# First eight projection tiles computed as chunks and weights land, levels placed between later tiles, and sixteen modulation rows moved beside the third mixer's output projection

### Which function is being tuned?

```python
def first_block(...):                      # 2 layers
    for l in range(DEPTH):
        mod = jax.nn.silu(c) @ w_ada[l] + b_ada[l]
        sh1, sc1, g1, sh2, sc2, g2 = jnp.split(mod[:, None, :], 6, axis=-1)
        h = rms_norm(x, norm_g[l, 0]) * (1.0 + sc1) + sh1
        parts = jnp.split(h @ w_in[l], split_idx, axis=-1)
        ...
        o_b = mixer_b(...)                 # gated linear recurrence: the "levels"
        mix = jnp.concatenate([o_a, o_b, o_c], axis=-1) @ w_out[l]
        x = x + g1 * mix
        h = rms_norm(x, norm_g[l, 1]) * (1.0 + sc2) + sh2
        x = x + g2 * conv_ffn(h, w_up[l], conv_w[l], conv_b[l], w_down[l])

def second_block(...):                     # layer 0: conv + forgetting attention, layer 1: sparse attention
    mods = jnp.einsum('bd,lde->lbe', jax.nn.silu(c), ada_w) + ada_b[:, None, :]
    for layer in range(DEPTH):
        sh1, sc1, g1, sh2, sc2, g2 = jnp.split(mods[layer], 6, axis=-1)
        h = modulate(rms_norm_2(x, norm_g[layer, 0]), sh1, sc1)
        y = conv_fox_mixer(...) if layer % 2 == 0 else nsa_mixer(...)
        x = x + g1[:, None, :] * y
        h = modulate(rms_norm_2(x, norm_g[layer, 1]), sh2, sc2)
        x = x + g2[:, None, :] * peer_ffn(...)
```

### Which lines change?

In the first layer the first eight units are computed in an order by chunk and unit (`start_tiles`): the modulation rows are loaded in pairs (shift and scale of one chunk) between the units, each chunk is modulated as soon as its pair is dotted, GpSimd multiplies by the inverse norm, and ScalarE scales and shifts. The four banks are cleared first by a matmul with zeros, and every later matmul adds to them. The levels of the first layer go behind or into the jobs 7 to 10 instead of 5 to 9, ScalarE decays each level's factors behind a later drain, and VectorE's clears and bounds stand behind the first two jobs. Four dots of the first layer go from the levels into the attention (ten there instead of six), and one reciprocal goes from the attention to the levels. In the second layer six more dots are done beside the up projection and six fewer beside the down projection. The third mixer's 16 dots go from its start to its output projection, 6, 5 and 5 ahead of the three residual adds; their loads come behind units 24 (four rows) and 32 (twelve rows) of that mixer's stream.

```diff
@@ -611,13 +611,16 @@
-ADA_TURNS = [[24] + [2] * FC + [8, 8, 8, 0], [0] + [2] * FC + [8, 8, 8, 0]]
-ADA_LEVELS, ADA_UNITS, ADA_OUT = [4, 0], [[0] * 6 + [1] * 6, [0] * NATT], [(5, 5, 4, 0), (0, 0, 0, 0)]
+ADA_TURNS = [[24] + [2] * FC + [8, 8, 8, 0], [0] + [2] * 16 + [3] * 6 + [6, 6, 6, 0]]
+ADA_LEVELS, ADA_UNITS, ADA_OUT = [4, 0], [[0] * 4 + [1] * 6 + [2] * 2, [0] * NATT], [(5, 5, 4, 0), (0, 0, 0, 0)]
 EARLY = 2 * DEPTH * ADA
-ADA_FOX = EARLY - 16 - sum(map(sum, ADA_TURNS))
+assert EARLY - 16 - sum(map(sum, ADA_TURNS)) == 16
...
 LAG = 2
+LEVELS_MID = [{9: (2,), 10: (3,)}, {}]
+LEVELS_AT = [{7: (0,), 8: (1,), 10: (4, 5)}, {5: (0,), 6: (1,), 7: (2,), 8: (3,), 9: (4, 5)}]
+ada_row = lambda n: n % 2 * DC + n // 2 if n < 2 * DC else n % ADA
@@ -645,6 +648,8 @@
     sp.dma_start(crow[:, 0], io["c_rows"][:, 0]).then_inc(sem("c_in"), 16)
+    sp.dma_start(xT[:, :, :], io["xT_in"]).then_inc(sem("x_in"), 16)
+    sp.dma_start(consts[:, 0:FIRST], io["consts"][:, 0:FIRST]).then_inc(sem("ones_in"), 16)
@@ -657,7 +662,7 @@
             arrived = sem(f"ada_first{n // 2}") if n < 16 else sem(f"ada_in{n % ADA_RING}")
-            sp.dma_start(ada_slot(n), io["ada"][n // ADA, n % ADA]).then_inc(arrived, 16)
+            sp.dma_start(ada_slot(n), io["ada"][n // ADA, ada_row(n)]).then_inc(arrived, 16)
@@ -666,29 +671,29 @@
-    load_ada(4)
-    sp.dma_start(xT[:, :, :], io["xT_in"]).then_inc(sem("x_in"), 16)
-    sp.dma_start(consts[:, 0:FIRST], io["consts"][:, 0:FIRST]).then_inc(sem("ones_in"), 16)
-    load_ada(12)
+    for c in range(DC):
+        load_ada(2)
+        if c < RING // 2:
+            for k in (2 * c, 2 * c + 1):
+                load_unit(io["stream_first"][k], k)
+    sp.dma_start(consts[:, FIRST:N_CONST], io["consts"][:, FIRST:]).then_inc(sem("consts_in"), 16)
...
         turns = iter(ADA_TURNS[l][1:])
-        for k in range(U_LAYER):
+        for k in range(0 if l else RING, U_LAYER):
             load_unit(io["stream_first"][l * U_LAYER + k], l * U_LAYER + k)
-            if l == 0 and k == 1:
-                sp.dma_start(consts[:, FIRST:N_CONST], io["consts"][:, FIRST:]).then_inc(sem("consts_in"), 16)
-            if l == 0 and k == RING - 1:
+            if l == 0 and k == RING + 1:
                 sp.dma_start(mixc, io["mixer_consts"]).then_inc(sem("mixc_in"), 16)
-            if l == 0 and k == RING:
+            if l == 0 and k == RING + 4:
                 sp.dma_start(crow[:, 1], io["c_rows"][:, 1]).then_inc(sem("c2_in"), 16)
-            if k == RING + 2:
+            if k == RING + 6:
...
                 load_ada(next(turns))
-            elif at >= U_UP + 10 and (at - U_UP) % 5 == 1:
+            elif at - U_UP in (8, 13, 18):
@@ -708,8 +713,8 @@
         load_unit(io["stream_fox"][k], B_FOX + k)
-        if k >= RING - 1:
-            load_ada(2)
+        if k in (U_FOX - DC - 1, U_FOX - 1):
+            load_ada(4 if k < U_FOX - 1 else EARLY)
@@ -824,6 +829,26 @@
+    def start_tiles():
+        b = [open_job("in", 0, k) for k in range(4)]
+        pe.wait_ge(sem("zero_set"), 1)
+        for bank in b:
+            mm(bank[:, :], zero[:, :], xT[:, 0:2])
+        steps = []
+        for n in range(RING):
+            steps += [(c, i) for c in range(n) for i in (2 * n, 2 * n + 1) if i < RING]
+            steps += [(n, i) for i in range(min(2 * n + 2, RING))]
+        for c, i in steps:
+            if c == 0:
+                pe.wait_ge(sem(f"unit_in{i}"), 16)
+            pe.wait_ge(sem("h_ready"), c + 1)
+            ins = nc.tensor.matmul(b[i // 2][:, i % 2 * T:(i % 2 + 1) * T], ring[:, i, c], hT[:, c],
+                                   start=False, stop=True, skip_group_check=True)
+            if c == DC - 1:
+                ins.then_inc(filled("in", 0, i // 2)[0] if i % 2 else sem("units_used"), 2 if i in (2, 4, 6) else 1)
+        state["unit"] = RING - 1
@@ -894,9 +919,10 @@
             norm_stat(0)
+            start_tiles()
             pe.wait_ge(sem("consts_in"), 16)
-        for k in range(4):
-            if l and not k:
+        for k in range(4 if l else 0):
+            if not k:
@@ -906,14 +932,16 @@
                 tile_nat(b, 0, None)
+                for n in LEVELS_MID[l].get(k, ()):
+                    level(l, n)
...
                 tile_T(b, 0, hT, None)
+                for n in LEVELS_MID[l].get(k, ()):
+                    level(l, n)
                 tile_T(b, 1, hT, filled("in", l, k)[0])
-            if k >= 5 and k < 10:
-                level(l, k - 5)
-            if k == 9:
-                level(l, 5)
+            for n in LEVELS_AT[l].get(k, ()):
+                level(l, n)
@@ -1289,7 +1317,12 @@
                 wait(sem("h_scaled"), 8 * o + c + 1)
-                shift(c, full, "h_ready")
+                if o:
+                    shift(c, full, "h_ready")
+                    continue
+                wait(sem("first_mods"), c + 1)
+                A(hT[:, c], hT[:, c], ACT.Identity, bias=mod[:, 0, 0, c:c + 1], scale=gscale[:, 0, 0, c:c + 1])\
+                    .then_inc(sem("h_ready"), 1)
@@ -1469,22 +1502,24 @@
-    wait(sem("lb_max"), 1)
-    A(lbt[:, 2:4], lbt[:, 2:4], ACT.Exp).then_inc(sem("lb_exp"), 1)
...
         if l == 0:
-            wait(sem("c2_in"), 16)
-            A(crow[:, 1], crow[:, 1], ACT.Silu).then_inc(sem("c_silu"), 1)
+            wait(sem("lb_max"), 1)
+            A(lbt[:, 2:4], lbt[:, 2:4], ACT.Exp).then_inc(sem("lb_exp"), 1)
...
             A(fk[:, 2 * k:2 * k + 2], fk[:, 2 * k:2 * k + 2], ACT.Exp).then_inc(sem("f_exp"), 1)
+        for k in (2, 3) if l == 0 else ():
+            drain(qB[:, 2 * k - 4:2 * k - 2], "in", l, k)
...
         A(C2, fk, ACT.Ln).then_inc(sem("logf"), 1)
-        drain(qB[:, 0:2], "in", l, 2)
-        drain(qB[:, 2:4], "in", l, 3)
+        for k in (2, 3) if l else ():
+            drain(qB[:, 2 * k - 4:2 * k - 2], "in", l, k)
         for k in range(4, 11):
+            if l == 0 and k == 10:
+                decay(l, 5)
@@ -1512,7 +1547,7 @@
                     .then_inc(freed("in", l, k)[0], 1)
-            if k - 4 < NDEC:
+            if l and k < 10:
@@ -1525,6 +1560,8 @@
                 roots(rsq, "statC", l, 2)
+            if l == 0 and 5 <= k < 10:
+                decay(l, k - 5)
@@ -1543,6 +1580,9 @@
         A(gB, gB, ACT.Silu).then_inc(sem("gate_silu"), 1)
+        if l == 0:
+            wait(sem("c2_in"), 16)
+            A(crow[:, 1], crow[:, 1], ACT.Silu).then_inc(sem("c_silu"), 1)
@@ -1700,6 +1740,9 @@
         G.tensor_scalar(gain, gain, SCALE, 1.0, ALU.mult, ALU.mult).then_inc(sem("q_gains"), 1)
+    pool.wait_ge(sem("rstd_first"), 1)
+    for c in range(DC):
+        G.tensor_tensor(hT[:, c], xT[:, c], rstd[:, :], ALU.mult).then_inc(sem("h_scaled"), 1)
@@ -1750,7 +1793,7 @@
                 wait(sem("c_silu"), 2)
-            l, ch = n // ADA, n % ADA
+            l, ch = n // ADA, ada_row(n)
@@ -1856,32 +1899,43 @@
     V.memset(epsc[:, :], EPS).then_inc(sem("eps_set"), 1)
+    V.memset(zero[:, :], 0.0).then_inc(sem("zero_set"), 1)
...
     seq(V.tensor_tensor(lbt[:, 3], lb1, lbt[:, 0], ALU.subtract), "lb_max")
...
+    def bounds():
+        wait(sem("lb_exp"), 1)
...
+    first_b = col("bada", 0, 0, 2 * DC).rearrange("p (a c) -> p a c", c=DC)
+    for c in range(DC):
+        do_ada(2)
+        m = mod[:, 0, 0:2, c]
+        seq(V.tensor_tensor(m, m, first_b[:, :, c], ALU.add))
+        seq(V.scalar_tensor_tensor(out=gscale[:, 0, 0, c:c + 1], in0=mod[:, 0, 1, c:c + 1], scalar=1.0, in1=col("ng1", 0, c),
+                                   op0=ALU.add, op1=ALU.mult), "first_mods")
+        if c == 0:
+            wait(*freed("norm", 0, 0))
+            seq(V.reciprocal(rstd[:, :], std[:, :]), "rstd_first")
     for l in range(DEPTH):
-        if l == 0:
-            norm(0)
-        for z in (vA, vC, vB, Cx[:, :, 0:1]):
-            seq(V.memset(z, 0.0))
+        def clear():
+            for z in (vA, vC, vB, Cx[:, :, 0:1]):
+                seq(V.memset(z, 0.0))
+        if l:
+            clear()
@@ -1891,6 +1945,9 @@
             dve.sem_inc(sem("fx_ready"), 1)
+        if l == 0:
+            clear()
+            bounds()
@@ -1944,7 +2001,9 @@
-        beside = {3: norm_A, 7: lambda: (rotary_A(0), keys_A())}
+        turn = lambda: (rotary_A(0), keys_A())
+        beside = {3: norm_A, 7: turn} if l else {7: lambda: roots_C(3)}
+        before = {} if l else {2: norm_A, 4: turn}
@@ -1952,8 +2011,8 @@
                 seq(V.tensor_tensor(d, c2, ref, ALU.subtract), "diffs")
-            if step == 1:
-                do_ada(ADA_LEVELS[l])
+            if step in before:
+                before[step]()
@@ -1985,7 +2044,7 @@
         attention(("att", l), units_of(l), l * NATT, ADA_UNITS[l],
-                  {0: lambda: roots_C(3), 1: lambda: roots_C(0), 2: lambda: roots_C(1), 3: lambda: roots_C(2), 4: norm_C, NATT + 2: lambda: roots_B(0), NATT + 3: lambda: roots_B(1)})
```

(24 more changed lines are left out.)

### What does the profiler show before the change?

The page is one execution under the profiler, slowest core; times in us unless marked ns, Lnnn a source line. Parts: engine busy times, 40 slices in busy tenths (PEclk is TensorE's granted clock), DMA queues, the critical chain, the costliest instruction groups (busy, mean ns, idle before and its releaser), DMA issues.

```text
span 2515.5 us, 45757 instructions
## 1 busy us (share of the span) xinstructions
PE 2433.3 (97%) x17188; PEld 2286.2 (91%) x17188; DVE 1623.8 (65%) x3768; ACT 848.1 (34%) x2205; POOL 287.6 (11%) x378
## 2 busy tenths in 40 slices
PE   5989999999999999999999999999999999999999
PEld 4878889888888978999999999988899999999998
DVE  6785664673665552795887883334639958878634
ACT  2542120344211112323665540022622246655300
POOL 0020110011010001010111111100300101111111
PEclk8999999999999999999999999989999999999999
DMA  9337888422887852599999999963037989999997
GB/s 368 111 121 297 305 281 325 161 68 93 319 304 285 322 187 85 186 414 361 391 405 384 406 405 414 392 213 123 18 107 278 415 329 410 408 375 413 407 414 295
DMA packets 172064, 729.14 MB, mean 290 GB/s; under 512 B 19216, under 2 KB 19728, under 8 KB 146960
## 3 DMA queue, kind: packets, MB, share of 16 engines
q1 hardware_dynamic: 143568, 523.86, 55.8%
q0 software_dynamic: 27648, 201.34, 19.7%
q10 hardware_dynamic: 704, 2.10, 0.4%
HBM read 724.07 MB, written 1.05 MB: 288 GB/s over the span
## 4 chain that ended last, share of the span: by engine, by line
PE 85%; DMA 6%; DVE 5%; ACT 2%; issue 1%; SPq 0%; DVEq 0%; ACTq 0%
PE banks L732 37%; PE lev L1103 22%; PE banks L1049 20%; DMA ring<-in_peer_u 3%; PE lev L732 2%; DMA extra<-in_ada 2%; DMA arena<-in_ada 1%; PE banks L1030 1%; PE lev L1030 1%; DVE arena L1754 1%; DVE arena L1922 1%; ACT arena L1363 0%; PE lev L873 0%; ACT arena L1337 0%; DVE arena L1838 0%
## 5 line engine op out<-in xcount | busy, mean ns | idle before, releaser
L732 PE MATMUL banks<-hT,ring 128*128 128x256 f32 (+1 forms) x3024 | 632.7, 371 | 22.4 <-ACT hT L1281 22.2
L732 PEld LDWEIGHTS banks<-hT,ring 128*128 128x128 f32 x3024 | 554.5, 192 | 97.5 <-issue 21.5
L1049 PE MATMUL banks<-hT,ring 128*128 128x160 f32 x4096 | 579.2, 301 | 3.0 <-DMA ring<-in_peer_u 2.9
L1103 PE MATMUL lev<-arena,ring 128*128 x4096 | 576.5, 301 | 0.0
L1049 PEld LDWEIGHTS banks<-hT,ring 128*128 128x128 f32 x4096 | 559.2, 190 | 4.6 <-DMA ring<-in_peer_u 2.1
L1103 PEld LDWEIGHTS lev<-arena,ring 128*128 128x128 f32 x4096 | 558.9, 190 | 0.0
L1725 POOL DMA_INDIRECT arena<-in_peer_rows,keysb x192 | 183.9, 958 | 1138.6 <-DVE consts L2132 680.7
L732 PE MATMUL banks<-arena,ring 128*128 128x256 f32 (+2 forms) x1648 | 284.7, 334 | 5.9 <-issue 4.6
L732 PEld LDWEIGHTS banks<-arena,ring 128*128 128x128 f32 x1648 | 258.7, 192 | 30.7 <-issue 4.9
L2179 DVE SCALAR_TENSOR_TENSOR extra<-consts,chT 128x192 bf16<-128x192 f32 x640 | 223.9, 410 | 17.8 <-ACT arena L1410 17.7
L2144 DVE CUSTOM_DVE_ANT_0 arena<-arena 128x1024 f32<-128x1024 f32 x64 | 78.2, 1222 | 165.7 <-DMA arena<-in_peer_rows,keysb 165.7
(11 more groups left out here) (280 smaller groups left out, 2303.8 us busy)
## 6 DMA issues: line engine op xcount, KB each, us to landing
ring<-in_peer_u SPq DMA_DIRECT2D x256, 512.0 KB
ring<-in_peer_v SPq DMA_DIRECT2D x256, 512.0 KB
ring<-in_stream_first SPq DMA_DIRECT2D x192, 512.0 KB
arena<-in_ada SPq DMA_DIRECT2D x104, 512.0 KB, 5.2
extra<-in_ada SPq DMA_DIRECT2D x88, 512.0 KB, 5.2
ring<-in_stream_nsa SPq DMA_DIRECT2D x45, 512.0 KB
ring<-in_stream_fox SPq DMA_DIRECT2D x41, 512.0 KB
arena<-in_peer_rows,keysb POOLq DMA_INDIRECT x192
```

The lines of the kernel that those rows point to most:

```text
L732: ins = nc.tensor.matmul(o, lhsT, rhs, start=start, stop=stop, **kw)
L1049: ins = nc.tensor.matmul(banks[k // 2 % 4][:, (k % 2) * ND:(k % 2 + 1) * ND], ring[:, u % RING, c], hT[:, c, NS:T], start=c == 0, stop=c = ...
L1103: ins = nc.tensor.matmul(lev[c // 4][:, (c % 4) * T + NS:(c % 4 + 1) * T], ring[:, u % RING, c], a[:, bass.ds(g, 1), k], start=False, stop ...
```

### What were the times without the change?

| | before |
|---|---|
| time, median of 3 runs | 2516.19 us (2515.73 to 2516.23) |
| the profiled execution's own time | 2517.34 us |
| its span | 2515.5 us |
| PE busy | 2433.3 us (97%) |
| DVE busy | 1623.8 us (65%) |
| ACT busy | 848.1 us (34%) |
| mean granted TensorE clock | 0.989 |
| chain that ended last | PE 85%, DMA 6%, DVE 5%, ACT 2%, issue 1% |
| one dot of a modulation row (L1754) | 1227 ns mean, 104 of them, and 1241 ns, 88 of them |

### What did the forecast say?

The kernel was taken as TensorE-bound nearly everywhere, so only its idle or lower-clock stretches could give time back: 2516.2 - 14 (start) - 7 (third mixer) = 2495 us, range 2486 to 2506.

### Faster or slower?

Change in run time: -0.28%.

The changed kernel takes 2509.97 us (median of 11 runs, 2505.01 to 2513.30); the kernel before, run beside it, 2516.19 us (11 runs, 2514.85 to 2518.59). The ratio is 0.9972 with a 95% interval of 0.9965 to 0.9980: faster by 6 us, where 21 were forecast, and outside the range given (2486 to 2506). The profiled execution took 2510.32 us, its span is 2508.5 us.

The account below looks back on a forecast made before the run.

Parts of the forecast that it names:

- 14 us at the start: First layer's start: chunks flowing in as they come start attention 15 to 18 us earlier; about 14 us gained in all.
- 7 us in the third mixer: Third mixer: moving the dots beside the output projection empties a wait of about 9.5 us; gain about 7 us.
- 2 to 3 us come back as a wait in the residual: Third mixer's output projection, 29.04 us: 16 dots and three adds need about 23 us of VectorE; 2 to 3 us lost.
- the emptied input projection would give 9.5 us: Third mixer, 888 to 908 us: TensorE did 50 matmuls where 96 fit; emptying this wait gives about 9.5 us.
- the first eight units end near 46 us: First layer's start: last chunk lands at about 39 us; first eight units end near 46 instead of 66 us.
- step from the tiles to the attention: First layer: gate chain starts at about 44.5 instead of 53 us, so attention starts 15 to 18 us earlier.
- the attention grows by 3.2 us: First layer's VectorE-bound attention: four more dots add 5 us, one reciprocal leaving it saves 1.8 us.
- strongest way to end slower: First tiles stay at 1.2 GHz (7 us later), late rows lengthen the output projection some 17 us: about 2530 us; slower 0.03.

### Why the direction was right and the size wrong

**What was forecast.** The change should save 14 us at the start and 7 us in the third mixer, for 2495 us. Measured were 2509.97 against 2516.19 us, ratio 0.9972 (0.9965 to 0.9980). By the two chains of waits the start gave 4 us and the third mixer 1 us up to the first expert tile. About 2 us more appear later in the profiled execution, in a place that the change doesn't touch, where TensorE's granted clock differs between executions of the same kernel: sixteen records took 6.74 us in the kernel before, and 3.69 and 6.66 us in two executions of the changed one.

**The main cause of the outcome.** The change removed the waits that it was aimed at, and most of that came back as new waits before it reached the next stage. At the start the last projection ended 17.6 us earlier; the levels behind it took 6.3 us of that back, the attention 7.2 us, and 4 us were left. This is read from the traces. In the third mixer it is shown by an experiment: its input projection shrank by 7.9 us, from 95.5 to 87.7 us, and the stretch behind it grew by 6.8 us. With the loads of the last twelve modulation rows left out, all dots staying, the kernel took 2501.87 us, 8 us less than the changed one, and the output projection up to the query projection took 37.3 instead of 44.1 us. So it is the landing of these rows, and not VectorE's dots, that gave back what had been won: they can be fetched only as the ring of four comes free, VectorE waited 5.2 us in total for them, TensorE then 4.3 us for the last residual add. Behind this wait its clock was lower: sixteen matmul records of 128 columns took 3.62 us, and 1.95 us in the kernel without the loads. With the third mixer put back as before the kernel took 2512.46 us beside 2517.33 us for the kernel before, so the start carries most of the gain. Against the 21 us of the forecast some 10 us are missing at the start (6.3 us behind the last projection, 4.0 us in the attention beyond the 3.2 us that were counted) and 6 us in the third mixer (some 4.3 us in the residual, 1.6 us in the input projection).

**The step "2 to 3 us come back as a wait in the residual" failed in size.** It came to 6.8 us. I had counted 23 us of VectorE against 29 us of TensorE and seen room for the landings. But the wait ends in the last residual add, where TensorE has nothing else to do, and it costs twice: the wait of 4.3 us, and the half rate behind it. That the emptied input projection would give 9.5 us was 1.6 us too much (7.9).

**The step "the first eight units end near 46 us" failed.** They ended at 51.5 us. The last chunk was ready at 45.2 us, about as forecast, but the step let only the last eight matmuls follow it, and TensorE was not that far. Its 128 records take 28.4 us and began at 21.79 us, when the first chunk was ready, so they could not end before 50.2 us; waits for late chunks added 1.3 us. With GpSimd's multiplications by the inverse norm left out, TensorE began at 20.78 us, waited 0.41 us for chunks and ended at 49.8 us, still far from 46. Those multiplications had made the chunks late: beside them VectorE's dots took 1.62 to 1.72 instead of 1.22 us and its small operations about 0.6 instead of 0.16 us; without them the durations were back at 1.23 and 0.16 us. The Trainium skill, page "SBUF — State Buffer", section "Who interferes with whom", says that a VectorE instruction with two SBUF inputs contends with a GpSimd instruction that reads SBUF. The trace agrees, and both sides pay: a dot took 0.4 to 0.5 us longer, and the multiplications took between 0.72 and 1.76 us. Also, the chunked order frees the eight ring slots almost together, so the weights of the following tiles came too late, and TensorE waited 2.2 us for them.

**The step from the tiles to the attention failed.** I had let the earlier tiles, held back only by VectorE's gate chain, start the attention 15 to 18 us earlier. The gate chain was not the limit: with its clears and bounds moved into idle time it ended 3.8 us earlier, while level 0 (83.4 us) and the first score maximum (128.4 us) did not move. TensorE's order is: with the first eight tiles done one after the other again, level 0 and the first score maximum came some 18 us later, and the kernel took 2526.02 us (up to 3 us of this can be a wait for constants that this order brings with it). The last projection did end 17.6 us earlier (115.4 instead of 133.0 us). But the levels had been put late, so that four of the eight still stood behind it, where it had been two, and by the chain of waits these go at the pace of VectorE's decays: 13.0 us to the first score maximum instead of 6.7 us. In an execution in which the clock stayed at 1.00 (four dots of the attention were left out there) these levels still took 12.2 us, so the lower clock is not the main reason. That maximum came 11.2 us earlier. No run put the levels back between the earlier tiles, so that their late place is to blame is argued and not shown.

**The step "the attention grows by 3.2 us" failed as well.** From the first score maximum to the start of the last mixer product it took 46.9 us (128.44 to 175.32 us) instead of 39.7 us (139.65 to 179.30 us), 7.2 us more. Behind a gap of 2.2 us ahead of the levels 6 and 7 TensorE's clock fell to 0.72 and later again to 0.83 (means of 10 us), where it had been 1.00 in the kernel before. The Trainium skill, page "TensorE: Matmul & The Clock Gate", section "What's actually happening", puts it as "the default state is throttled, and activity releases the throttle". The trace agrees: with the gap filled by matmuls of zeros the clock stayed at 1.00 up to 140 us in the one execution profiled. It did so once with the gap too, so the gap does not decide alone. That filling overran the gap, and the kernel took 2509.99 us beside 2511.03 us, so the clock's share of the whole isn't shown. Nor is that of the four dots that had been moved into the attention: without them one execution took 2503.47 us, with the attention at 42.4 us and the clock at 1.00, but the median fell only to 2507.76 us. So the cause of these 4 us beyond the forecast stays open between the two.

**The strongest way to end slower** had two parts. A clock of 1.2 GHz in the scattered first tiles did not come: the windows from 20 to 50 us show 1.00. The slow landing of the late modulation rows did, with some 7 us instead of 17.

### What carries over to other kernels?

Work moved out of one stage takes its loads with it: ask not only whether the engine has time for it in the new place, but whether the data can be there, and how deep its ring is. When the first tiles of a stage come earlier, follow the order of the engine that does them to the next thing that waits; what has been put late in that order ends last, however early the tiles are. And an idle gap of a few us on TensorE may be paid twice, once as the gap and once at half rate behind it.

### What did the runs show of the hardware that was not expected?

GpSimd's elementwise multiplications (128 x 256 f32) slowed VectorE's two-input dots of 128 x 1024 from 1.22 us to 1.62 to 1.72 us, and its operations on one or two columns from 0.16 to about 0.6 us; they themselves took 0.72 to 1.76 us. A gap of 2.2 us on TensorE was followed by a granted clock of 0.53 to 0.72 in the 10 us stretch of the profile from 120 to 130 us, in six profiled executions, and by 1.00 in one with the same gap. The single executions of the changed kernel, 2505 to 2513 us, go with their mean granted clock, 0.994 to 0.990. A matmul of 128 x 128 by 128 x 512 in f32 took 0.89 us at full clock.
